# A hybrid decoder layer on eight cores: transpositions of prefix and mixer by DMA, PSUM banks from a table, and the up projection of group 0 in the mixer's tail

## The diff under test

The five kinds of transpositions in prefix and mixer leave TensorE and ScalarE. In their place SP issues a DMA from SBUF to SBUF that transposes a tile of 128 x 1024 bf16 (256 KB): `n0x` (h0 to hT), `kx` (kt to ktok), `mx`, `n1x`, `cx` (mix and hc to tT). There are 64, 32 and 3 x 33 = 99 of them. TensorE still transposes the FFN's tiles (`n2t`) and the memory's (`mmt`).

```
-            elif kind == "ktt":
-                pe.wait_ge(*at("kt", s))
-                ub = UB(key)
-                for i in range(8):
-                    ins = pe.transpose(ub[:, i * 128:(i + 1) * 128], kt[:, i * 128:(i + 1) * 128], ident)
...
-            elif kind in ("me", "n1e", "cte"):
-                src = {"me": "mt", "n1e": "n1t", "cte": "ct"}[kind]
-                act.wait_ge(*at(src, s))
...
-                ins = A(out=tT[s % 2].rearrange("p k t -> p (k t)"), in_=UB((src, s))[:, 0:1024], func=AF.Copy)
...
+            elif kind == "n0x":
+                sp.wait_ge(*at("n0h", s))
+                if s >= 4:
+                    sp.wait_ge(*at(*hT_reader[s // 2 - 2]))
+                i = s % 2 * 128
+                sp.dma_start_transpose(out=hT[s // 2 % 2][:, :, i:i + 128], in_=h0[s % 2]).then_inc(hx(s)[0], 16)
+            elif kind == "kx":
+                sp.wait_ge(*at("kt", s))
+                if s >= 1:
+                    sp.wait_ge(*at("sacc" if s <= NP else "u", s - 1))
+                sp.dma_start_transpose(out=ktok.rearrange("p (i k) -> p i k", k=128), in_=kt).then_inc(s_kx, 16)
+            elif kind == "mx":
+                sp.wait_ge(*at("on", s))
+                sp.wait_ge(*at("rec", s // 2))
+                if s - 2 > FB:
+                    sp.wait_ge(*at("vw", s - 2))
+                sp.dma_start_transpose(out=tT[s % 2], in_=mix[s % 2]).then_inc(bx(kind, s)[0], 16)
...
+            elif kind == "cx":
+                sp.wait_ge(*at("cp", s))
+                sp.wait_ge(*at("cs", s))
+                sp.dma_start_transpose(out=tT[s % 2], in_=hc[s % 2]).then_inc(bx(kind, s)[0], 16)
```

PSUM banks are named in the table (`wo.31:2` takes banks 2 and 3; `n2t` takes one bank alone), and the wait is for the last readers of just these banks:

```
-        unit[key] = u
-        before[key] = last.get(u)
-        last[u] = rd
+        if key not in bank:
+            bank[key] = 2 * (n_ffn % 4)
+            n_ffn += 1
+        mine = range(bank[key], bank[key] + (1 if kind in ONE else 2))
+        before[key] = sorted({last[i] for i in mine if i in last})
+        for i in mine:
+            last[i] = rd
```

The tables of all five engines are written anew, and they now hold group 0's up projection with its norms, weights and small steps, interleaved with the last blocks of the mixer. Two lines of TensorE's table:

```
-mt.63 ct.62 wo.63 vw.62 n1t.63 cs.63 ct.63 vw.63
+vw.61:6 n2t.2:0 n2t.3:0 cs.62:4 wo.63:6 up.0.0:0 uph.6:2 up.0.1:4 vw.62:2 up.0.2:0 cs.63:4 up.0.3:2 uph.7:0
```

More of the change, by code:

```diff
@@ L86 @@
[L86 to L90, removed]
@@ L425, in build_program, with add @@
     at = st.at
[L426 removed]
+    bank = {}
     for eng, text in ORDER.items():
         for n, token in enumerate(text.split()):
[L430 to L431 removed]
+            name, _, at_bank = token.partition(":")
+            kind, *args = name.split(".")
+            args = tuple(int(a) for a in args)
+            st.add(n - 1e6, eng, kind, *args)
+            if at_bank:
+                bank[(kind,) + args] = int(at_bank)
+    in_table = {key for _, _, _, key in st.placed}
+    def add(place, eng, kind, *args):
+        if (kind,) + args not in in_table:
+            st.add(place, eng, kind, *args)
     tf = 0.0
@@ L555, in build_program, with hx, bx @@
     s_wc = sem("s_wc")
+    s_hx = [sem(f"s_hx{i}") for i in range(4)]
+    s_bx = [sem(f"s_bx{i}") for i in range(2)]
+    s_kx = sem("s_kx")
+    def hx(b):
+        return s_hx[b % 4], 16 * (b // 4 + 1)
+    def bx(kind, b):
+        return s_bx[b % 2], 16 * (3 * ((b - FB - 1) // 2) + ("mx", "n1x", "cx").index(kind) + 1)
     s_up = [sem(f"s_up{i}") for i in range(7)]
@@ L580, in tensor_engine @@
             kind, s = key[0], key[1]
-            if key in before and before[key] is not None:
-                pe.wait_ge(*at(*before[key]))
-            u = U(key) if key in unit else None
-            if kind == "n0t":
-                pe.wait_ge(*at("n0h", 2 * s + 1))
-                pe.wait_ge(*at("cdve", 0))
-                ub = UB(key).rearrange("p (b k t) -> p b k t", b=2, k=8)
-                for b in range(2):
-                    for k in range(8):
-                        ins = pe.transpose(ub[:, b, k, :], h0[b][:, k * 128:(k + 1) * 128], ident)
-            elif kind == "mmt":
+            for reader in before.get(key, ()):
+                pe.wait_ge(*at(*reader))
+            u = U(key) if key in bank and kind not in ONE else None
+            if kind == "mmt":
                 pe.wait_ge(*at("mh", 1))
@@ L795, in scalar_engine @@
                 table("gelu_apprx_tanh_and_others")
+            elif kind in ("pw", "en", "ep", "w", "ex", "ce") and have == "gelu_apprx_tanh_and_others":
+                table("exp_and_others")
             if kind == "cact":
```

470 lines of the change are left out of this document (240 added, 230 removed), and 6 rows, old and new, of tables (READER, UNIT).

## What the kernel has to compute

```
h = rms_norm(x, mix_pre_norm)
z = h @ w_in                         # q_a, k_a, v_a, q_h, f_h, i_h, g_h
attn = sliding_window_sink_attention(q_a, k_a, v_a, sinks)    # 8 heads of 64, window 128
rec  = hgrn2_group(q_h, f_h, i_h, g_h, lb, out_norm)          # gated recurrence, 4 heads of 128
x = x + rms_norm(concat(attn, rec) @ w_out, mix_post_norm)
h = rms_norm(x, ca_pre_norm)         # cross-attention into 256 memory tokens, 4 heads
s = (h @ wq) @ (mem_n @ wk).T / 16;  c = softmax(s) @ (mem_n @ wv) @ wo
x = x + rms_norm(c, ca_post_norm)
h = rms_norm(x, ffn_pre_norm)        # GeGLU with a causal depthwise convolution of width 3
u = conv3(h @ w_up) + conv_b
x = x + rms_norm((gelu(u[:, :2816]) * u[:, 2816:]) @ w_down, ffn_post_norm)
```

## Where the time went without the edit

| | us |
|---|---|
| median of 3 runs | 2380.17 |
| the profiled execution | 2380.99 |
| its span on the slowest core (core 0) | 2379.4 |
| spans of the eight cores | 2369.3 to 2379.4 |
| busy: TensorE, VectorE, ScalarE, GpSimd | 2005.4, 1474.3, 1270.6, 487.3 |
| granted TensorE clock, mean | 0.934 |

### Its profile

One profiled execution on the slowest core, in us unless ns is written; L12 is line 12 of the kernel. 1 busy time (PEld: TensorE's weight loads), 2 busy tenths in 40 slices (PEclk: granted clock), 3 DMA queues, 4 the chain that ended last, 5 costly groups with the idle time before them and its releaser, 6 DMA issues.

```text
span 2379.4 us, 39953 instructions; the slowest of 8 cores (2369.3 to 2379.4 us)
## 1 busy us (share of the span) xinstructions
PE 2005.4 (84%) x12674; PEld 1113.4 (47%) x12852; DVE 1474.3 (62%) x2265; ACT 1270.6 (53%) x2045; POOL 487.3 (20%) x1285
## 2 busy tenths in 40 slices
PE   3877788888888788878877648999999999999998
PEld 2654555454545445544544324444444444444443
DVE  2555555555555555645555337586869696969694
ACT  3766665665566565655665324354535353536362
POOL 1221122322233222322131012111111111111100
PEclk9997988898899899988989869999999999999999
DMA  9653312232222222111100074111111111111101
GB/s 259 150 131 121 115 19 54 57 68 54 62 53 65 54 63 63 46 36 36 36 28 19 18 234 157 54 54 63 45 63 45 63 45 63 45 63 45 63 27 54
DMA packets 45132, 165.82 MB, mean 70 GB/s; under 512 B 4848, under 2 KB 5104, under 8 KB 44400
## 3 DMA queue, kind: packets, MB, share of 16 engines
q1 hardware_dynamic: 39712, 137.56, 17.1%
q0 software_dynamic: 5216, 25.69, 6.7%
HBM read 154.85 MB, written 51.38 MB: 87 GB/s over the span
## 4 chain that ended last, share of the span: by engine, by line
PE 70%; DVE 9%; issue 7%; ACT 6%; DMA 4%; POOL 3%; DVEq 0%; ACTq 0%; POOLq 0%; SPq 0%
PE ps L761 24%; PE ps L723 14%; PE ps L772 13%; PE ps L607 7%; PE ps L628 6%; DMA stg_sb<-wst 3%; PE ps L710 2%; DVE mix_sb L1176 1%; POOL rrr_sb L1295 1%; POOL sm_sb L1295 1%; DVE tmp_sb L1209 1%; ACT mix_sb L947 1%; DVE rss_sb L1162 1%; ACT hc_sb L959 1%; POOL rrt_sb L1292 1%
## 5 line engine op out<-in xcount | busy, mean ns | idle before, releaser
L761 PE MATMUL ps<-h2T_sb,upw_sb 128*128 128x512 bf16 x2749 | 608.4, 380 | 37.5 <-DVE cb_sb L1266 19.7
L761 PEld LDWEIGHTS ps<-h2T_sb,upw_sb 128*128 128x128 bf16 x2816 | 273.9, 98 | 360.8 <-issue 36.8
L772 PE MATMUL ps<-dnw_sb,aT_sb 128*128 128x512 bf16 x1383 | 303.9, 379 | 1.3
L1256 DVE SCALAR_TENSOR_TENSOR cb_sb<-ps,vecs_sb,cb_sb 128x511 f32<-128x511 f32 x352 | 247.5, 745 | 62.7 <-ACT cb_sb L993 56.0
L1292 POOL TENSOR_SCALAR sm_sb<-sm_sb 128x1 f32<-128x1 f32 x230 | 60.7, 264 | 995.0 <-ACT junk_sb L1013 310.0
L993 ACT ACTIVATE cb_sb<-ps,vecs_sb 128x512 f32<-128x512 f32 x352 | 254.7, 774 | 0.8 <-DVE aT_sb L1275 0.8
L1266 DVE SCALAR_TENSOR_TENSOR cb_sb<-ps,vecs_sb,cb_sb 128x510 f32<-128x510 f32 x352 | 246.4, 742 | 0.2 <-issue 0.2
L772 PEld LDWEIGHTS ps<-dnw_sb,aT_sb 128*128 128x128 bf16 x1408 | 136.9, 98 | 161.2
L1209 DVE SCALAR_TENSOR_TENSOR tmp_sb<-ps,sm_sb,wb_sb 128x1024 f32<-128x1024 f32 x66 | 84.7, 1284 | 151.0 <-POOL sm_sb L1295 150.7
L1295 POOL TENSOR_TENSOR sm_sb<-sm_sb 128x1 f32<-128x1 f32 x230 | 141.3, 614 | 34.0 <-POOL sm_sb L1292 7.9
L723 PE MATMUL ps<-wK_sb,tT_sb 128*128 128x512 bf16 x513 | 127.0, 402 | 19.9 <-DVE tmp_sb L1209 7.9
(11 more groups left out here) (176 smaller groups left out, 3185.7 us busy)
## 6 DMA issues: line engine op xcount, KB each, us to landing
X_sb<-xall SPq DMA_DIRECT2D x64, 512.0 KB, 4.3
x2d<-X_sb SPq DMA_DIRECT2D x33, 512.0 KB, 2.9
xn_sb<-x2d SPq DMA_DIRECT2D x33, 512.0 KB, 5.2
xr_sb<-x2d SPq DMA_DIRECT2D x32, 512.0 KB, 4.8
out<-xr_sb SPq DMA_DIRECT2D x32, 512.0 KB, 2.7
stg_sb<-wst SPq DMA_DIRECT2D x24, 512.0 KB, 10.4
upb<-wup POOLq DMA_DIRECT2D x22, 512.0 KB, 6.0
upw_sb<-upb SPq DMA_DIRECT2D x22, 512.0 KB, 17.3
```

What stands on the lines that cost most here:

```text
L761: ins = mm(u[:, 512 * v:512 * v + 512], upw[:, j, v * 1024 + k * 128:v * 1024 + (k + 1) * 128], h2T[:, k, :], start=k == 0, stop=k == 7)
L772: ins = mm(u[:, n * 512:(n + 1) * 512], aT[:, j, i * 128:(i + 1) * 128], dnw[:, j, n * 512:(n + 1) * 512], start=j == 0, stop=j == NJ - 1)
L1256: ins = dve.scalar_tensor_tensor(cb[n % 3][:, v, 1:512], U(("up", s, j))[:, v * 512:v * 512 + 511], vecs[:, V_CW + 44 + 2 * j + v:V_CW + 4 ...
```

## Expected

No engine is full in the mixer; TensorE is nearest, idle on PSUM readers. Gains of 150 (mixer), 8 (prefix), 4 (last pair) and 60 us (crossing) sum to 222: 2158 us, range 2080 to 2295.

## Measured

Run time went down by 9.0%.

The changed kernel takes 2165.93 us in the median of four runs (2164.11, 2164.48, 2167.38 and 2436.19 us), the kernel before 2380.07 us (2379.52 to 2382.88). The ratio is 0.9096, with a 95% interval of 0.9078 to 0.9113. The forecast was 2158 us, a gain of 222 us; 214 us were measured.

What follows compares the result with a forecast made beforehand.

Steps and rivals of the forecast that it cites:

- crossing and group 0: Last wO to first down product: up weights issued earlier, first up directly behind last wO; 114 us, 60 us gained.
- The mixer, busy time: Mixer pair: 72 TensorE transpositions removed save 4.0 us, so TensorE's busy time falls from 49.8 to 45.8 us.
- The mixer, idle time: 16 mixer pairs: TensorE's 178.2 us of idle time, mostly waits for readers of PSUM units, falls under 100 us.
- What is left of the old waits: Mixer: mix's 22.3 us go, fixed banks remove half of the other 156 us; 4.9 us a pair stays idle.
- Lateness of the transpositions and SP's queue: Mixer: transpositions over 3.7 us stop TensorE and a late DMA holds up those behind it; 0.8 us a pair added.
- The landing time itself: Transposing DMAs of 256 KB: 3.5 us from issue to landing, taken between a plain store and a load.
- The reading of the waits: Mixer: TensorE mostly waits for previous readers of dealt PSUM units, three mix rows with 62.0 us, not for its data.
- The bookkeeping by operation: Mixer pair: removed transpositions, removed waits and added lateness priced separately and summed; 60.9 to 51.5 us, 150 us gained.
- Prefix and last pair: Prefix, in part limited by its transfers, gains 8 us; last pair, fewer waits against longer chains, gains 4 us.
- The first: Transpositions land after 5.5 to 6 us behind X loads or slow issue; mixer pair 57.5 us, kernel 2280 us; chance 0.18.
- The second: SP's queue bounds the mixer, slower from a hold of 7.1 us; about 2600 us at 8 us; chance 0.10.
- The third: Crossing: last blocks' transpositions behind up weights cost 8 us each, the gain falls from 60 to 20 us, 2198 us; chance 0.07.

## Review

### Why the prediction was right, and where not

**The time and its sign.** Right: 2165.93 us in a range of 2080 to 2295, 8 us from the forecast. It was helped by two misses that nearly cancel: 23 us too much in the mixer, 15 us too little in crossing and group 0.

**The mixer, busy time.** Right: 45.8 us a pair forecast, 45.5 measured. The granted clock of 0.93 in place of 0.90, which the sum did not have, helped in this.

**The mixer, idle time.** The text expected under 100 us in the 16 pairs; it is 120. Two terms. What is left of the old waits was put at 4.9 us and is 7.5 - 3.3 = 4.2 us: near, but the half that was taken away was a free choice. Lateness of the transpositions and SP's queue was put at 0.8 us and is 3.3 us a pair: this term, 2.5 us x 16 = 40 us, is the one that was mis-sized. The text's own mark for it, over 3 us a pair of waits for tT's DMAs, was just missed (28.9 + 16.4 us are 2.8 a pair); with those for hT and ktok it is 3.3. In its parts the whole miss is 40 us here, less 11 us of old waits (0.7 a pair) and 5 us of busy time (0.3 a pair) that came out better: 24 us, the 23 of the table. The landing time itself, 3.5 us, was right to 0.2 us in the median, and too low for the mean of 4.2 us: the prediction has one landing time for all, and nothing in it for the third of the transpositions that took over 4.2 us in the time of GpSimd's copies.

**The reading of the waits.** The text says of three rows with 62.0 us that they are no data that the waiting matmul needs. For the third, 18.1 us at L710, this is not so: these are the transpositions of mix, and mix is their data. The sum did not suffer, as it takes away the 22.3 us of mix's transpositions by themselves; but with the DMAs wO still waits 16.4 us for the transposed mix.

**The bookkeeping by operation.** This failed, though the sum did not show it. The text gave the DMAs 4.0 us of TensorE and 1.4 us of mix's waits, and the banks 4.9 us a pair, as if each came by itself. Alone, the banks give 37.5 us in the mixer, the DMAs nothing, and both together make the whole kernel 52 us slower; the reordering then gives 195 us. The sentence "there is room for it in 50 us, but the order must spend it" had the mechanism, and the sum has only the 0.8 us of lateness for it. What the new order would give with TensorE's transpositions was not tried.

**Prefix and last pair.** 8 and 4 us forecast, 8.3 and 5.5 measured; the first is within the spread between cores (5 us on their mean) and proves little. The reason given, a stretch in part limited by its transfers, is not borne out by the halved X loads.

**Crossing and group 0.** 60 us forecast, 75.3 measured. The overlap came as described: first up 3.5 us after the last wO, upw landing after 4.7 us instead of 17.3. The step that failed is "4.8 us a step, by VectorE and the chain through ScalarE". VectorE was busy 69.3 of 105.7 us there, which is a share and no bound; the wait of 0.9 us ahead of each up product was for the unit. Named units make the step 3.86 us and the group 15.9 us shorter. The 114 us that the text took for wO to the first down product, 97 us of work and 17 of waits, were 98.6.

**The rivals.** The first (57.5 us a pair by landings of 5.5 to 6 us) did not happen as a whole: the median landed in time and the pair is 53.0 us. But part of its mechanism is there, landings of up to 9.7 us, though not behind the X loads that it names: 32 of the 38 over 4.2 us overlapped a copy of GpSimd's. The second needed a hold of 7.1 us; it is 1.24 us in the median. The Trainium skill, "VectorE: DVE Perf Modes", The three transpose paths, has 1309 ns for one 128x128 transposition by DMA; here eight such squares in one DMA land after 3.3 to 3.5 us and four after 2.5 us, so squares do not add up one by one, as the 10.5 us beside that rival would have it. The third (the crossing gives nothing) did not happen: the last blocks' transpositions stood among up weights that took 4.7 us.

### What to carry to other kernels

When transpositions move from TensorE to DMAs, price the number of issues in the queue (here 1.24 us each) and the places in the order before their readers, not the engine time saved: in the old order the same DMAs made this kernel 1.6% slower, and the new order was worth 195 us. Look at the late landings and not only at the median, and at which other DMAs run beside them. When a wait for a buffer's reader repeats at every step, ask first whether another buffer was free, before the reader's engine is called the bound. A DMA share near 1 did not mean here that fewer bytes would help.

### What was not expected of the hardware

A transposing DMA holds SP's queue 1.24 us for 256 KB and 1.23 us for 128 KB, four times a plain DMA of 512 KB (0.33 us), with single holds of up to 5.3 us in the mixer and 16.6 us in the prefix. Its 1056 packets take 1.6 us of all 16 engines, 164 GB/s by its 262 KB, where the prediction's estimate of 3.0 us to the landing went by 261 GB/s. Beside a copy of 512 KB issued by GpSimd, a transposition took 5.2 us to land on the mean, and 3.4 us without one. The halved X loads lowered the rate from 254 to 200 GB/s at a share that stayed at 0.98.
